# Taps, bias and S5 rates as rows turned on TensorE in a feed-forward stage

**Trace summary.** How to read it: one execution, slowest core, us unless ns; L and a number is a source line. 1 busy time by engine, 2 the same in 40 slices (tenths; PEclk the granted TensorE clock), 3 DMA queues, 4 the chain that set the end, 5 groups by cost and what they waited for, 6 DMA issues and landing times. The chain is left out here.

```text
span 3337.4 us, 39816 instructions
## 1 busy us (share of the span) xinstructions
PE 3119.9 (93%) x15115; PEld 2548.3 (76%) x15115; DVE 1426.8 (43%) x2254; ACT 1116.6 (33%) x1460; POOL 755.6 (23%) x482
## 2 busy tenths in 40 slices
PE   8998899899999999989999999968798999999988
PEld 6676777777877788868888888757677888878766
DVE  4345224411135523334434433463533556555666
ACT  4344234411156612322222222142231545324333
POOL 2000100012221222211122112422523333123333
PEclk9999999999999999989999999978799999899979
DMA  3110211022221223141121112024032211322223
GB/s 129 41 32 7 60 36 29 1 62 60 66 60 42 60 57 116 55 75 44 38 62 44 44 38 63 6 89 94 9 98 84 62 35 30 108 41 72 85 72 120
DMA packets 275518, 194.09 MB, mean 58 GB/s; under 512 B 66616, under 2 KB 246968, under 8 KB 275392
## 3 DMA queue, kind: packets, MB, share of 16 engines
q1 hardware_dynamic: 273280, 191.33, 20.3%
q10 hardware_dynamic: 2112, 1.05, 0.1%
HBM read 165.77 MB, written 26.57 MB: 58 GB/s over the span
## 5 line engine op out<-in xcount | busy, mean ns | idle before, releaser
L136 POOL TENSOR_TENSOR w_low<-w_raw,w_high 128x1024 fp32r<-128x1024 f32 (+1 forms) x180 | 417.4, 2319 | 1865.8 <-ACT w_high L129 1861.4
L154 PE MATMUL pu<-act_high,w_high 128*128 128x512 f32 x704 | 276.9, 393 | 12.7 <-POOL w_low L136 8.7
L129 ACT ACTIVATE w_high<-w_raw 128x1024 fp32r<-128x1024 f32 (+1 forms) x180 | 179.3, 997 | 313.8 <-PE mix_banks L154 163.6
L154 PE MATMUL pu<-act_low,w_high 128*128 128x512 f32 x704 | 276.3, 392 | 0.0
L154 PE MATMUL pu<-act_high,w_low 128*128 128x512 f32 x704 | 276.0, 392 | 0.0
L154 PE MATMUL mix_banks<-act_high,w_high 128*128 128x512 f32 x640 | 254.2, 397 | 10.3 <-ACTq L607 6.0
L154 PE MATMUL mix_banks<-act_high,w_low 128*128 128x512 f32 x640 | 249.9, 390 | 0.0
L154 PE MATMUL mix_banks<-act_low,w_high 128*128 128x512 f32 x640 | 249.8, 390 | 0.0
L154 PEld LDWEIGHTS pu<-act_high,w_high 128*128 128x128 f32 x704 | 133.6, 190 | 41.6 <-POOL w_low L136 9.3
L1710 DVE TENSOR_TENSOR x<-x,pd 128x512 f32<-128x512 f32 x176 | 118.0, 686 | 93.8 <-PE pd L1639 93.8
L154 PEld LDWEIGHTS pu<-act_high,w_low 128*128 128x128 f32 x704 | 133.7, 190 | 28.2
(11 more groups left out here) (646 smaller groups left out, 7268.5 us busy)
## 6 DMA issues: line engine op xcount, KB each, us to landing
w_raw<-in_w_in SPq DMA_DIRECT2D x106, 512.0 KB, 4.2
w_raw<-in_ffn_up SPq DMA_DIRECT2D x44, 512.0 KB, 3.8
w_raw<-in_w_out SPq DMA_DIRECT2D x24, 512.0 KB, 4.0
v_raw<-in_ffn_down SPq DMA_DIRECT2D x11, 1024.0 KB, 4.9
decay<-acum_rows SPq DMA_DIRECT2D x16, 512.0 KB, 3.7
x_ring<-in_x SPq DMA_DIRECT2D x8, 512.0 KB, 9.9
m_part<-gate SPq DMA_DIRECT2D x8, 512.0 KB
other<-m_part SPq DMA_DIRECT2D x8, 512.0 KB, 3.8
```

The costliest lines, as they stand in the source:

```text
L129: act.activation(self.high[slot][:, 0:nk, :], self.raw[slot][:, 0:nk, :], ACT.Copy).then_inc(self.s("high", slot), 1)
L136: pool.tensor_tensor(self.low[slot][:, 0:nk, :], self.raw[slot][:, 0:nk, :], self.high[slot][:, 0:nk, :].bitcast(F32), ALU.subtract).then_ ...
L154: last = pe.matmul(out[:, h, :] if not halves else out[h], w[slot][:, k, :], x[:, k, cols], start=(n == 0), stop=(n == 3 * nk - 1))
```

**Timings so far.**

| what | value |
|---|---|
| time, median of 3 runs | 3333.56 us (3332.59 to 3337.74) |
| the profiled execution | 3339.15 us, span 3337.4 us |
| mean granted TensorE clock | 0.96 |
| TensorE busy over the span | 3119.9 us (93%) |
| VectorE, ScalarE, GpSimd busy | 1426.8, 1116.6, 755.6 us |
| packets of the span, of these under 512 bytes | 275518, 66616 |
| mean rate of the transfers | 58 GB/s |

**Task.**

```python
# feed-forward, D_FF = 2816, CONV_FFN = 3
h = rmsnorm(x, norm2_g[l])
u = causal_dwconv(h @ ffn_up[l], ffn_conv_w[l], ffn_conv_b[l])   # y = b + sum_j shifted(x, j) * w[j]
u_gate, u_val = jnp.split(u, 2, axis=-1)
x = x + (jax.nn.gelu(u_gate) * u_val) @ ffn_down[l]
...
# S5 rates, 32 groups of 64 states
lr = jnp.minimum(lam_re, -S5_MIN_NEG); li = lam_im
step = jnp.exp(log_step)[:, None]
mag = jnp.exp(lr * step); ang = li * step
ab_re, ab_im = mag * jnp.cos(ang), mag * jnp.sin(ang)
```

**Modification.** The taps, the bias and the S5 rates are loaded in their own layout, 128 channels to a row of 512 bytes, TensorE turns them with three transposes between the first two projections into a free PSUM bank, and ScalarE copies them to where they were. The logarithms of the steps are broadcast to all partitions in one transfer and picked apart by ScalarE. The first turn's loads of weights now stand ahead of the loads of the C matrices, and the rates ahead of both.

```diff
@@ -1576,8 +1576,11 @@
         W = WeightTiles(core, ctx, sem, KD)
         S5 = S5Parameters(core, sem, T)
         V = WeightTiles(core, ctx, sem, G, D, name="v", slots=1, ready=False)
-        taps = sbuf(core, ctx, "taps", [P, 3, 2 * FCH])
-        bias = sbuf(core, ctx, "bias", [P, 2 * FCH])
+        conv = sbuf(core, ctx, "conv", [P, 4, 2 * FCH])
+        taps, bias = conv[:, 0:3, :], conv[:, 3, :]
+        conv_rows = [sbuf(core, ctx, f"conv_rows{j}", [4 * FCH, P]) for j in range(2)]
+        lam_rows = sbuf(core, ctx, "lam_rows", [2 * S5_PAIRS, P])
+        log_step = sbuf(core, ctx, "log_step", [P, 2 * S5_PAIRS])
         UG = sbuf(core, ctx, "u_gate", [P, SEQ])
         UV = sbuf(core, ctx, "u_val", [P, SEQ])
         FH = sbuf(core, ctx, "f_high", [P, G, SEQ], F32R)
@@ -1586,21 +1589,23 @@
         pD = psum(core, ctx, "pd", [P, 4, HALF])
         flat = lambda t: t[:, :, :].rearrange("p a b -> p (a b)")
         pC = flat2(pD[:, 0:2, :]).rearrange("p (i n x) -> p i n x", i=2, n=4)
+        small_bank = pD[:, 3, :]
         with nc.Block() as block:
 
             @block.sync
             def _(sp):
-                for j in range(3):
-                    sp.dma_start(taps[:, j, :], per_channel(io["ffn_conv_w"][0, j])).then_inc(sem("small"), 16)
-                sp.dma_start(bias[:, :], per_channel(io["ffn_conv_b"][0])).then_inc(sem("small"), 16)
+                for j in range(4):
+                    vector = io["ffn_conv_w"][0, j] if j < 3 else io["ffn_conv_b"][0]
+                    sp.dma_start(conv_rows[j // 2][j % 2 * 2 * FCH:(j % 2 + 1) * 2 * FCH, :], vector.rearrange("(k p) -> k p", p=P)).then_inc(sem("small"), 16)
+                S5.load_rows(sp, lam_rows, log_step)
                 def turn(i):
                     for j in range(G):
                         W.load(sp, 0, i * G + j, up[:, bass.ds((i * G + j) * P, P)])
                         W.load(sp, 1, i * G + j, up[:, bass.ds((i * G + j + FCH) * P, P)])
                         if j == 0:
                             V.load(sp, 0, i, down[bass.ds(i * (G * P), G * P), :])
+                turn(0)
                 S5.load_c(sp)
-                turn(0)
                 S5.load(sp)
                 with sp.Fori(1, NG) as i:
                     turn(i)
@@ -1626,6 +1631,14 @@
                     W.wait(pe, slot, i * G + j)
                     pe.wait_ge(sem(f"pu_free{slot}"), i * G + j + 1)
                     W.multiply(pe, slot, pU[slot], AH, AL)
+
+                def turn_rows():
+                    pe.wait_ge(sem("small"), 64)
+                    pe.wait_ge(sem("lam_rows"), 32)
+                    for j in range(2):
+                        pe.transpose(small_bank[:, j * 4 * FCH:(j + 1) * 4 * FCH], conv_rows[j][:, :], core.ident[0:4 * FCH, 0:4 * FCH])
+                    pe.transpose(small_bank[:, 8 * FCH:8 * FCH + 2 * S5_PAIRS], lam_rows[:, :],
+                                 core.ident[0:2 * S5_PAIRS, 0:2 * S5_PAIRS]).then_inc(sem("rows_turned"), 1)
 
                 def output(i):
                     V.wait(pe, 0, i)
@@ -1652,6 +1665,7 @@
                     project(i, 1, 1)
 
                 project(0, 0, 0)
+                turn_rows()
                 project(0, 0, 1)
                 S5.on_pe(pe, pC)
                 project(0, 1, 0)
@@ -1663,7 +1677,10 @@
 
             @block.scalar
             def _(act):
-                act.wait_ge(sem("small"), 64)
+                act.wait_ge(sem("rows_turned"), 1)
+                act.activation(conv[:, :, :], small_bank[:, 0:8 * FCH].rearrange("p (j k) -> p j k", j=4), ACT.Copy).then_inc(sem("conv"), 1)
+                S5.take_rows(act, small_bank[:, 8 * FCH:8 * FCH + 2 * S5_PAIRS], log_step)
+                act.wait_ge(sem("conv"), 1)
 
                 def group(i, more):
                     for j in range(G):
@@ -3224,15 +3241,24 @@
 
     def load(self, sp):
         io, sem, T = self.core.io, self.sem, self.T
-        two = lambda name: io[name][0].rearrange("(q r) p -> r p q", r=2)
-        for r in range(2):
-            half = slice(r * S5_P, (r + 1) * S5_P)
-            sp.dma_start(T.lam[half, 0, :], two("s5_lambda_re_2")[r]).then_inc(sem("lam"), 16)
-            sp.dma_start(T.lam[half, 1, :], two("s5_lambda_im_2")[r]).then_inc(sem("lam"), 16)
-            sp.dma_start(T.lam[half, 2, :], io["s5_log_step_2"][0].rearrange("(q r) -> r q", r=2)[r].partition_broadcast(S5_P)).then_inc(sem("lam"), 16)
         for i, name in enumerate(("s5_b_re_2", "s5_b_im_2")):
             for r in range(2):
                 sp.dma_start(T.B[r * S5_P:(r + 1) * S5_P, i, :, :], io[name][0].rearrange("(q r) p h -> r p q h", r=2)[r]).then_inc(sem("b"), 16)
+
+    def load_rows(self, sp, rows, log_step):
+        io, sem = self.core.io, self.sem
+        for i, name in enumerate(("s5_lambda_re_2", "s5_lambda_im_2")):
+            sp.dma_start(rows[i * S5_PAIRS:(i + 1) * S5_PAIRS, :], io[name][0].rearrange("(q r) p -> q (r p)", r=2)).then_inc(sem("lam_rows"), 16)
+        sp.dma_start(log_step[:, :], io["s5_log_step_2"][0].partition_broadcast(P)).then_inc(sem("log_step"), 16)
+
+    def take_rows(self, act, turned, log_step):
+        sem, T = self.sem, self.T
+        act.activation(T.lam[:, 0:2, :], turned.rearrange("p (i q) -> p i q", i=2), ACT.Copy).then_inc(sem("lam"), 1)
+        act.wait_ge(sem("log_step"), 16)
+        for r in range(2):
+            half = slice(r * S5_P, (r + 1) * S5_P)
+            src = log_step[half, :].rearrange("p (q r) -> p q r", r=2)[:, :, r]
+            act.activation(T.lam[half, 2, :], src, ACT.Copy).then_inc(sem("lam"), 1)
 
     def load_c(self, sp):
         io, sem, T = self.core.io, self.sem, self.T
@@ -3249,7 +3275,7 @@
 
     def on_act_step(self, act):
         sem, v = self.sem, self.T.v
-        act.wait_ge(sem("lam"), 96)
+        act.wait_ge(sem("lam"), 3)
         act.activation(v[:, 0, :], self.T.lam[:, 2, :], ACT.Exp).then_inc(sem("step"), 1)
 
     def on_act_powers(self, act):
@@ -3278,7 +3304,7 @@
         c1, c2, c3 = two_pi_parts()
         dve.memset(T.half_pi[:, :], np.pi / 2)
         done(dve.tensor_tensor_scan(count[:, :], self.core.ones[:, :], self.core.ones[:, :], -1.0, ALU.mult, ALU.add))
-        dve.wait_ge(sem("lam"), 96)
+        dve.wait_ge(sem("lam"), 3)
         lr, li = v[:, 1, :], lam[:, 1, :]
         done(dve.tensor_scalar(lr, lam[:, 0, :], -1e-4, None, ALU.min))
         dve.wait_ge(sem("step"), 1)
```

**Effect.** Run time stayed within half a per cent, down by 0.27%.

| what | value |
|---|---|
| time after, median of 8 runs | 3325.93 us (3323.25 to 3328.55) |
| time before, beside it, median of 8 runs | 3334.30 us (3332.59 to 3337.74) |
| ratio, 95% interval | 0.9973 [0.9962, 0.9983], that is 5.7 to 12.7 us faster |
| the profiled execution after | 3328.55 us, span 3326.8 us |
| packets of the span under 512 bytes | 38004 (66616 before) |

The taps, the bias and the rates had 28672 elements (4 x 44 x 128 and 6 x 64 x 16); 28612 packets under 512 bytes are gone.

A forecast was written before the change was run, and what follows sets the result against it. TensorE was taken to bound the feed-forward stage. Gaps of 13.2 us, less 0.4 for transposes and 0.7 for VectorE's chain, gave a gain of 12.1 us and 3321.5 us, range 3317 to 3327.

The forecast's parts named there:

- TensorE's two pauses: In group 0, ahead of the loop: waits of 3.89 and 4.79 us for weights' low parts, 13.2 us with lower-clock restarts; both go.
- 0.4 us for the transposes: After TensorE's first projection: three transposes turn the rows, 0.13 us each, 0.4 us taken off the gain.
- Both pauses come from SyncE's queue: Group 0: taps and bias in 4-byte pieces delay the first weights to 1441.75; the splitting engines are not the cause.
- the rates' pieces must go for the second: SyncE's queue behind the first weights: the rates and B hold it until the next weights at 1474.56.
- VectorE's chain of angles: Partly hidden by the second gap; ends some 2 us after the next projection and may stop TensorE for 0.7 us.
- C landing late: Queued behind 2 MB of weights, some 12 us late, then a 3 us low-clock restart: about 3337 us; slower by over 0.2% 0.03.

**Why the kernel got faster, and why by less than forecast.**

**The main cause.** Before, the taps and the bias went out of SyncE's queue as 22528 pieces of 4 bytes and held it for 11.7 us at the start of the stage; the weights and all that is loaded for the S5 part (C, the rates and B) stand behind them in the same queue. As rows of 512 bytes they take 1.5 us. With everything behind them earlier, TensorE's two pauses for weights, one in group 0 and one ahead of group 1's first projection, are gone. A kernel that has the rows for taps and bias, but the rates again in pieces of 4 bytes, shows it: 0.9971 of the time before [0.9960, 0.9982], against 0.9973 [0.9962, 0.9983] for the whole change. The other half, rates as rows with taps and bias in pieces, gives 0.9999 [0.9989, 1.0008], and moving the loads of weights ahead of C alone gives 1.0001 [0.9991, 1.0011]. No run has the rows with C still ahead of the weights, so it isn't shown whether the new order adds anything to them.

**TensorE's two pauses, 13.2 us with the restarts at the lower clock: held.** From the stage's first multiplication to the down projection the change takes 57.62 us instead of 70.65, 13.0 us less; forecast, with 0.4 us for the transposes, were 12.8. The three transposes took 0.42 us (1437.31 to 1437.73).

**Both pauses come from SyncE's queue: held; that the rates' pieces must go for the second: not so.** The forecast treated the rates as the holder of the queue ahead of the next weights. In pieces, behind rows for the taps, they still hold it for 14.4 us (1433.84 to 1448.26). But they start 9.0 us earlier than before and hold it 5.5 us less (before it was 19.9 us, 1442.84 to 1462.73), so the next weights leave at 1461.0 instead of 1474.6 and their low part is done at 1468.8, 1.8 us before TensorE reaches them at 1470.6. In this chain a transfer costs by its place behind others, and the costs of two of them don't add.

**The pieces.** Packets under 512 bytes fell by 28612, and the taps, bias and rates had 28672 elements of 4 bytes. The Trainium skill, "DMA: Bandwidth & Descriptors", Rules for kernel authors, says that a transfer whose last dimension isn't contiguous is broken into one descriptor per element and should be rearranged so that it is. The traces agree by that count.

**VectorE's chain of angles, put at 0.7 us of TensorE's time: the step that was mis-sized.** It costs TensorE a pause of 2.91 us, and of the 13.0 us gained at the down projection 3.2 are given back, so the loop starts 9.8 us earlier than before instead of 12.1. The chain held the adds, and these hold the PSUM banks. With the chain moved behind the adds of group 1 the loop runs 3.1 us earlier than with the change, so nearly all that was given back is the chain's. About 2.1 of the 2.9 us are one operation of the chain that takes 2.42 us instead of 0.31; it starts 0.14 us after a GpSimd subtraction and ends 0.16 us after it (1487.27, 1487.11). With GpSimd made to wait for the chain, it takes 0.31 us and the pause is 0.81 us, close to the forecast 0.7. Before the change no subtraction met the chain (the nearest ended at 1485.71 and began at 1497.80, the chain ran from 1489.32 to 1494.89), and the forecast had no term for such a meeting. The Trainium skill, "SBUF — State Buffer", Who interferes with whom, says that a VectorE instruction with two inputs in SBUF contends with a GpSimd instruction that reads SBUF, and that issue order decides which of the two blocks; the traces agree, with 2.42 us beside 2.40 us of GpSimd, which had started first.

**C landing late, some 12 us after TensorE wants it, named as the way to slower: it didn't happen here, but it is real.** With the change TensorE turns C without a wait. With the rates as rows, the taps in pieces and C behind the weights, it waits 4.34 us for C, and 2.79 us in the kernel before with the loads of weights moved ahead of C.

**The sum.** Forecast were 12.1 us and 3321.5 us; measured are 8.4 us between the medians (5.7 to 12.7 by the interval) and 3325.93 us, inside the range. The way held, and so did the part of the mechanism on the queue and the pauses; the need for the rates as rows and the size of VectorE's chain did not. The runs' interval still holds 12.1 us; that the gain is smaller is read from the traces. In the loop 9.8 us show, 10.1 at the end of the stage. The 2.3 us missing in the loop are what is given back beyond the forecast (3.2 - 0.7 = 2.5 us), less the 0.2 us by which the down projection came sooner than forecast (13.0 - 12.8). Between 10.1 us at the stage's end and 8.4 us between the medians no cause is shown; the runs of one kernel spread by some 5 us.

**What to carry to other kernels.**

When one queue starts all transfers of a stage, read the wait of a consumer back to the first transfer in that queue, not to the one just ahead of it: shortening the first may make the others harmless, and shortening a later one, or swapping two, may only move the pause. When TensorE comes earlier, list what the other engines did in the pause that is taken away, since that work now stands in its way. And check which GpSimd operation a VectorE chain will newly run beside.

**What the runs showed of the hardware.**

Whether VectorE stands still beside GpSimd goes by the instruction. In the kernel before, the operation at L1721, with one input in PSUM, took its usual 1.28 us from 1455.54 under a GpSimd subtraction that ran from 1455.21 to 1457.59. The product behind it, with both inputs in SBUF, started at 1456.93 and took 1.74 us, to 1.08 us after the subtraction's end; the shortest of the 22 such products of the stage takes 1.29 us. In VectorE's timeline and then GpSimd's of the kernel before:

```profile
1455.54 1.28 DVE L1721 SCALAR_TENSOR_TENSOR u_val<-pu,taps,u_val 128x1022 f32<-128x1022 f32 x1
1456.93 1.74 DVE L1726 TENSOR_TENSOR u_val<-u_val,u_gate 128x1024 f32<-128x1024 f32 x1
```

```profile
1455.21 2.38 POOL L136 TENSOR_TENSOR w_low<-w_raw,w_high 128x1024 fp32r<-128x1024 f32 x1 [2.06 <-ACT w_high L129]
```

That shortest product shows the other order. It started at 2154.78, 0.29 us ahead of a small GpSimd operation, and it was this one that took long, 1.48 us where the same operation takes 0.62 a little earlier. VectorE's timeline and then GpSimd's of the kernel before:

```profile
2154.78 1.29 DVE L1726 TENSOR_TENSOR u_val<-u_val,u_gate 128x1024 f32<-128x1024 f32 x1
```

```profile
2152.99 0.62 POOL L3363 TENSOR_TENSOR scratch_b<-bb,powers 128x256 f32<-128x256 f32 x1
...
2155.07 1.48 POOL L3363 TENSOR_TENSOR scratch_b<-bb,powers 128x256 f32<-128x256 f32 x1
```

A pause of TensorE does not always cost clock. Behind the wait of 2.79 us for C, in the kernel before with the loads of weights moved ahead of C, the granted clock was 0.66 from 1452 to 1457 (0.50, the lower of its two levels, 1.2 GHz, from 1453 to 1455); behind the wait of 2.91 us for VectorE, in the changed kernel, it was 1.00 (2.4 GHz) from 1491 to 1496. In both kernels TensorE had multiplied without a wait since the stage's start. So the length of a pause alone does not tell whether the clock falls, nor for how long: behind the pause of 7.9 us ahead of the last down projection, 7 multiplications run at the lower clock with the change and 14 with the chain of angles moved. The first two stretches, in that order:

```profile
1452.00:1457.00 5.00, 5.00 (x20) 0.66 0.04 0
```

```profile
1491.00:1496.00 5.00, 5.00 (x22) 1.00 0.02 3
```
